# A quarter of each slab's low part: from a subtraction on GpSimd to an adding transfer

## Chip, cores, metric

The kernel runs on one core of a Trainium2 chip. The metric is the device time of one execution in microseconds.

## What is computed

Two transformer blocks in float32 over 512 tokens of width 1024, one after the other. The first has gated linear attention, differential attention and dilated attention, and two feed-forward layers with a convolution. The second has feed-forward layers with modulation computed from a condition, one of them over 256 context tokens too, attention with rotary positions, pooling, and a gated mixer. Nearly all of the work is products of activations with weights:

```python
def swiglu(h, w13, w2):
    a, b = jnp.split(h @ w13, 2, axis=-1)
    return (jax.nn.silu(a) * b) @ w2

def half_ffn(x, g, shift, scale, gate, w13, w2):
    return x + 0.5 * gate * swiglu(modulate(x, g, shift, scale), w13, w2)
```

## The kernel before

**Slabs.** All weights come from HBM as a stream of 299 slabs of 128 partitions by 2048 columns (1 MB). `PLAN` lists the stages in order: even_in, even_out, conv0 (34 slabs), odd_in0, odd_in1, odd_out, conv1 (34), ctx_ffn (34), ffn00 (34), a_in, ctx_kv, a_in2, a_out, ffn01 (34), ffn10 (34), c_in, c_out, ffn11 (34). `raw`, `whi` and `wlo` have two buffers each; slab s uses buffer s % 2.

**Precision.** A float32 product is made of three: high by high, high by low, low by high. So each slab is split. ACT copies `raw` to `whi`, rounded to fp32r, in two halves of 1024 columns (L1300 counts `whi_half`, L1302 counts `whi_done`). The low part is `wlo = raw - whi`. Its first 512 columns (`WPOOL`; 256 in ctx_ffn, from `pool_part`) are POOL's (L3072, counts `wlo_pool_done`), the other 512 of the first half and the second half are DVE's (L2047, L2052, the latter counts `wlo_done`). TensorE waits for all three counts before a slab (`slab_split`). SP waits for both low-part counts of slab s - 2 before it loads slab s into `raw`. The split of slab s + 2 begins when TensorE has finished slab s (`slab_done`), so it has the time of slab s + 1.

**Feed-forward stages.** Up slabs give a gate and a value chunk each; ACT and DVE make the product `stg`, ACT its high part `mid_hi` (L1481, counts `hi_done`) and POOL its low part `mid_lo` (L3119, counts `lo_done`). conv0 and conv1 have a convolution on ACT and DVE ahead of that. Down slabs add to the residual `x`. The last four slabs of a stage have 6 of 8 row chunks (`SHORT`: their split covers 1536 columns). In ctx_ffn a matmul has 256 tokens and a slab takes about half the time. In ffn01, ffn10 and ffn11 most up slabs are computed with seven instead of eight block products (`seven_products`); these runs have their own split by ACT and DVE, and the ordinary slab after each run is split by ACT in the run's last step (L1615, L1616).

**Halved norms.** Where a stage's norm follows four down slabs (`halved`), the first two slabs of the next stage are split ahead of time into `xhi` and `xlo` (`EXTRA`), and their products start on the first half of the tokens. ACT's squares, DVE's sums and TensorE's statistics matmul (L630) belong to the norm; the second half of the squares stands behind the split of the second extra slab on ACT.

**Order.** The order on each engine is the order in which the code is written; engines meet by semaphores alone. SP issues the stream, ACT the stream of modulation weights `mraw`, POOL nothing.

Of the kernel before, what the change touches and what calls it, by code (L numbers as in the profile page):

```python
# [25 lines left out]
F32 = mybir.dt.float32  # L26
F32R = mybir.dt.float32r
U32 = mybir.dt.uint32
ALU = mybir.AluOpType
# [248 lines left out]
def build(nc, w_rank, stream, mod_stream, c_rows, params, xT, ctxT, keep, k_even, k_odd, k_a, w_a2, pool_w, w_spT, b_sp, out):  # L278
# [3 lines left out]
    with ExitStack() as es:  # L282
# [105 lines left out]
        whi_half = sem("whi_half")  # L388
        wlo_done = sem("wlo_done")
        wlo_pool_done = sem("wlo_pool_done")  # L390
        slab_done = sem("slab_done")
        half_done = sem("half_done")
        stg_ready = sem("stg_ready")
# [888 lines left out]
        def _(act):  # L1282
# [10 lines left out]
            def split_next(s, i2=0, halves=(0, 1)):  # L1293

                if s + 2 < NSLAB:
                    mid, end = columns_of(s + 2)
                    act.wait_ge(raw_loaded[s % 2], 16 * ((s + 2) // 2 + 1) + 8 * i2)
                    act.wait_ge(slab_done, s + 1 + i2)
                    if 0 in halves:
                        A(whi[:, s % 2, 0:mid], raw[:, s % 2, 0:mid], ACT.Copy).then_inc(whi_half, 1)  # L1300
                    if 1 in halves:
                        A(whi[:, s % 2, mid:end], raw[:, s % 2, mid:end], ACT.Copy).then_inc(whi_done, 1)  # L1302

# [14 lines left out]
            def split_extra(s):  # L1318

                act.wait_ge(raw_loaded[s % 2], 16 * (s // 2 + 1))  # L1320
                A(w_hi(s)[:, 0:HW], raw[:, s % 2, 0:HW], ACT.Copy).then_inc(whi_half, 1)
                A(w_hi(s)[:, HW:], raw[:, s % 2, HW:], ACT.Copy).then_inc(whi_done, 1)

            def load_ln_exp():
# [240 lines left out]
            def ffn_seven(name):  # L1565
# [23 lines left out]
                def seven(run, k):  # L1589
# [16 lines left out]
                    if not last:  # L1606
                        act.wait_ge(str_sum, run.sums(k + 1, "Z"))
                        A(fhi[:, W_Z:W_Z + 512], zw[:, 0], ACT.Copy).then_inc(str_hi, 1)
                        act.wait_ge(str_prod, run.product(k, "Q5"))
                        A(whi[:, :, W_X:W_X + 512], xy, ACT.Copy).then_inc(str_hi, 1)  # L1610
                    else:
                        mid, end = columns_of(k + 1)
                        act.wait_ge(str_prod, run.product(k, "Q2"))
                        act.wait_ge(raw_loaded[(k + 1) % 2], 16 * ((k + 1) // 2 + 1))
                        A(whi[:, (k + 1) % 2, 0:mid], raw[:, (k + 1) % 2, 0:mid], ACT.Copy).then_inc(whi_half, 1)  # L1615
                        A(whi[:, (k + 1) % 2, mid:end], raw[:, (k + 1) % 2, mid:end], ACT.Copy).then_inc(whi_done, 1)  # L1616
                    act.wait_ge(str_block, run.block(k, "C21"))
                    act.wait_ge(stg_ready, n - 1)
# [1441 lines left out]
        def _(pool):  # L3060
# [5 lines left out]
                ins.then_inc(pool_step, 1)  # L3066
                pool.wait_ge(pool_step, step[0])

            def split_w(slot, half_at, done_at, wd):
                pool.wait_ge(whi_half, half_at)  # L3070
                pool.wait_ge(slab_done, done_at)
                G.tensor_tensor(wlo[:, slot, 0:wd], raw[:, slot, 0:wd], whi[:, slot, 0:wd].bitcast(F32), ALU.subtract)\  # L3072
                    .then_inc(wlo_pool_done, 1)

            def split_extra(s):
                pool.wait_ge(whi_half, s - 1)
                G.tensor_tensor(w_lo(s)[:, 0:WPOOL], raw[:, s % 2, 0:WPOOL], w_hi(s)[:, 0:WPOOL].bitcast(F32),
                                ALU.subtract).then_inc(wlo_pool_done, 1)

            def splits(s0, n):  # L3080

                if s0 + n - 1 + 2 in EXTRA:
                    n -= 2
                    assert s0 + n + 2 in EXTRA
                    splits(s0, n)
                    for s in range(s0 + n + 2, s0 + n + 4):
                        split_extra(s)
                    return
                loop = max(0, min(n, NSLAB - 2 - s0)) // 2
                if loop > 1:  # L3090
                    with pool.Fori(0, loop) as i:
                        for j in range(2):
                            split_w((s0 + j) % 2, s0 + j + 1 + 2 * i, s0 + j + 1 + 2 * i, pool_part(s0))
                else:
                    loop = 0
                for s in range(s0 + 2 * loop, s0 + n):
                    if s + 2 < NSLAB:
                        split_w(s % 2, s + 1, s + 1, pool_part(s))

            def split_h(name, T=S, first=0, count=8):  # L3100

# [6 lines left out]
            def ffn(name, T):  # L3108
                s0, n0 = slab_of(name), SPLIT[name][0]

                def up(s, c0, cnt, slot_mid):
                    with pool.Fori(0, cnt // 2) as i:
                        for j in range(2):
                            split_w((s + j) % 2, s + j + 1 + 2 * i, s + j + 1 + 2 * i, pool_part(s0))
                            pool.wait_ge(hi_done, n0 + c0 + j + 1 + 2 * i)
                            dst = mid_lo[:, slot_mid, bass.ds(2 * i + j, 1), 0:T]
                            if T == CTX:
                                dst = mid_hi[:, slot_mid, bass.ds(2 * i + j, 1), T:]
                            G.tensor_tensor(dst,  # L3119
                                            stg[:, (n0 + c0 + j) % 2, 0:T].unsqueeze(1),  # L3120
                                            mid_hi[:, slot_mid, bass.ds(2 * i + j, 1), 0:T].bitcast(F32),
                                            ALU.subtract).then_inc(lo_done, 1)

                up(s0, 0, 8, 0)
                up(s0 + 8, 8, 8, 1)
                splits(s0 + 16, 4)
                up(s0 + 20, 16, 6, 0)
                splits(s0 + 26, 4)
                splits(s0 + 30, 4)

            def ffn_seven(name):
                s0, n0 = slab_of(name), SPLIT[name][0]
                runs = [r for r in RUNS if r.name == name]
                in_run = {k for r in runs for k in r.slabs()}

                def split_after(s):
                    if s + 2 < NSLAB and s + 2 not in in_run:
                        split_w(s % 2, s + 1, s + 1, pool_part(s0))

                def mid_low(c):  # L3140
                    pool.wait_ge(hi_done, n0 + c + 1)
                    G.tensor_tensor(mid_of(c)[1], stg[:, (n0 + c) % 2, :], mid_of(c)[0].bitcast(F32), ALU.subtract)\
                        .then_inc(lo_done, 1)

                for s in range(s0, s0 + 30):
                    split_after(s)
                    if s < runs[0].k0:
                        mid_low(s - s0)
                splits(s0 + 30, 4)
# [5 lines left out]
            at = slice(HW, HW + WPOOL)  # L3155
            G.tensor_tensor(wlo[:, 1, at], raw[:, 1, at], whi[:, 1, at].bitcast(F32), ALU.subtract)\
                .then_inc(wlo_pool_done, 1)
            splits(slab_of("even_in"), 12)
            projections_taken(pool, "even_in")
            n0 = SPLIT["even"][0]  # L3160
# [243 lines left out]
```

## Time and profile before

| | |
|---|---|
| median of 3 runs | 3252.82 us (3251.89 to 3252.99) |
| profiled execution, its own time | 3251.52 us |
| its span | 3249.7 us |
| busy: PE, DVE, ACT, POOL | 3202.8, 2220.9, 1439.1, 584.8 us |
| moved from HBM | 397.41 MB, 123 GB/s over the span |

The span goes from the first to the last instruction. In a timeline row stand the start, the duration, the engine, the source line, the operation and its tiles; in brackets the time for which the engine was idle before it and what released it. "x2" after a row means two like instructions in one row. Matmuls overlap, so the distance between starts is the pace, not their durations.

### The profile page before, as it was taken

Reading aid. Unit: us, or ns where it says so; the run is one execution under the profiler, and the core shown is the slowest. Engines: PE = TensorE matmul, PEld = TensorE weight load, DVE = VectorE, ACT = ScalarE, POOL = GpSimd, SP = SyncE. Lnnn points to the kernel's source line nnn. Section 1 sums busy time; section 2 is a strip of 40 time slices with the busy share of each in tenths; the row PEclk is TensorE's granted clock in tenths of the full one; section 3 lists DMA queues with packets and bytes.
Section 4 is the critical chain, followed back from the end, with each engine's and each line's share of the span. In section 5 each row is a group of like instructions: output and inputs, shape, how many; then the busy total and the mean of one; then the engine's idle time right before and its main releaser. Section 6 shows DMA issues by size and latency. Waiting matters only on the chain.

```text
span 3249.7 us, 50815 instructions
## 1 busy us (share of the span) xinstructions
PE 3202.8 (99%) x18558; PEld 2795.1 (86%) x18558; DVE 2220.9 (68%) x3153; ACT 1439.1 (44%) x2323; POOL 584.8 (18%) x395
## 2 busy tenths in 40 slices
PE   8989999999999999999999999999999999999999
PEld 6769888888888887898888877999999999899998
DVE  6567777764478777777666776777678676368674
ACT  5464433363554333554222356454345344444352
POOL 1111222110112221432323122200021001111000
PEclk9999999999999999999999999999999999999999
DMA  4203444421224444455555420222232233222232
GB/s 156 78 33 111 142 162 155 169 97 61 91 92 156 155 161 162 175 187 188 197 203 207 182 89 27 91 104 91 95 126 87 96 117 117 98 84 91 104 112 96
DMA packets 70227, 402.19 MB, mean 124 GB/s; under 512 B 7680, under 2 KB 10384, under 8 KB 31632
## 3 DMA queue, kind: packets, MB, share of 16 engines
q1 hardware_dynamic: 46544, 317.80, 27.4%
q10 hardware_dynamic: 23488, 81.73, 7.2%
q8 instruction: 129, 2.11, 0.3%
q14 instruction: 66, 0.54, 0.1%
HBM read 397.41 MB, written 2.10 MB: 123 GB/s over the span
## 4 chain that ended last, share of the span: by engine, by line
PE 95%; DVE 2%; issue 1%; ACT 1%; DMA 0%; DVEq 0%; SPq 0%; ACTq 0%
PE banks L696 15%; PE banks L698 15%; PE banks L697 15%; PE banks L605 6%; PE banks L606 6%; PE banks L607 6%; PE banks L813 5%; PE banks L814 5%; PE banks L812 5%; PE banks L694 2%; PE banks L737 1%; PE banks L739 1%; PE banks L738 1%; PE banks L693 1%; PE banks L1103 1%
## 5 line engine op out<-in xcount | busy, mean ns | idle before, releaser
L3072 POOL TENSOR_TENSOR wlo<-raw,whi 128x512 fp32r<-128x512 f32 (+1 forms) x233 | 354.7, 1522 | 2254.1 <-ACT whi L1300 1696.4
L696 PE MATMUL banks<-h_hi,whi 128*128 128x512 f32 x1632 | 642.7, 394 | 2.1 <-DVE h_lo L3042 0.9
L697 PE MATMUL banks<-h_lo,whi 128*128 128x512 f32 x1632 | 635.9, 390 | 0.0
L698 PE MATMUL banks<-h_hi,wlo 128*128 128x512 f32 x1632 | 635.8, 390 | 0.0
L1300 ACT ACTIVATE whi<-raw 128x1024 fp32r<-128x1024 f32 (+1 forms) x224 | 234.7, 1048 | 492.5 <-PE banks L698 305.5
L2052 DVE TENSOR_TENSOR wlo<-raw,whi 128x1024 fp32r<-128x1024 f32 (+1 forms) x233 | 352.7, 1514 | 23.5 <-ACT whi L1302 23.4
L696 PEld LDWEIGHTS banks<-h_hi,whi 128*128 128x128 f32 x1632 | 306.6, 188 | 72.1 <-issue 7.8
L697 PEld LDWEIGHTS banks<-h_lo,whi 128*128 128x128 f32 x1632 | 306.8, 188 | 64.8 <-issue 2.2
L698 PEld LDWEIGHTS banks<-h_hi,wlo 128*128 128x128 f32 x1632 | 306.7, 188 | 64.3
L2391 DVE SCALAR_TENSOR_TENSOR banks<-mraw,crow 128x1024 f32<-128x1024 f32 x188 | 288.4, 1534 | 44.9 <-DMA mraw<-mod_stream 32.3
L2047 DVE TENSOR_TENSOR wlo<-raw,whi 128x512 fp32r<-128x512 f32 (+1 forms) x229 | 208.8, 912 | 101.1 <-ACT whi L1300 98.7
L696 PE MATMUL banks<-mid_hi,whi 128*128 128x512 f32 x576 | 225.4, 391 | 0.0
L697 PE MATMUL banks<-mid_lo,whi 128*128 128x512 f32 x576 | 225.1, 391 | 0.0
L698 PE MATMUL banks<-mid_hi,wlo 128*128 128x512 f32 x576 | 224.9, 390 | 0.0
L1302 ACT ACTIVATE whi<-raw 128x1024 fp32r<-128x1024 f32 (+1 forms) x224 | 222.2, 992 | 0.0
L812 PE MATMUL banks<-xhi,whi 128*128 128x256 f32 x768 | 217.3, 283 | 0.0
L813 PE MATMUL banks<-xlo,whi 128*128 128x256 f32 x768 | 217.3, 283 | 0.0
L814 PE MATMUL banks<-xhi,wlo 128*128 128x256 f32 x768 | 217.3, 283 | 0.0
L2188 DVE SCALAR_TENSOR_TENSOR x<-banks,gates,x 128x512 f32<-128x512 f32 x92 | 64.9, 747 | 204.9 <-PE banks L607 144.8
L605 PE MATMUL banks<-mid_hi,whi 128*128 128x512 f32 (+1 forms) x480 | 167.3, 349 | 0.0
L606 PE MATMUL banks<-mid_lo,whi 128*128 128x512 f32 (+1 forms) x480 | 166.4, 347 | 0.0
L607 PE MATMUL banks<-mid_hi,wlo 128*128 128x512 f32 (+1 forms) x480 | 166.4, 347 | 0.0
(420 smaller groups left out, 7464.6 us busy)
## 6 DMA issues: line engine op xcount, KB each, us to landing
raw<-stream SPq DMA_DIRECT2D x297, 1024.0 KB, 4.8
mraw<-mod_stream ACTq DMA_DIRECT2D x144, 512.0 KB, 3.4
x<-xT SPq DMA_DIRECT2D x8, 256.0 KB, 6.7
out<-x SPq DMA_DIRECT2D x8, 256.0 KB, 2.1
ka<-k_a ACTq DMA_DIRECT2D x1, 1600.0 KB, 6.7
ko<-k_odd ACTq DMA_DIRECT2D x1, 1152.0 KB, 5.2
raw<-stream SPq DMA_DIRECT2D x2, 512.0 KB, 5.9
crow<-c_rows ACTq DMA_DIRECT2D x1, 1024.0 KB, 4.8
```

The lines of the kernel that those rows point to most:

```text
L605: mm(o, hi, r_hi, start=first, stop=False)
L606: mm(o, hi, r_lo, start=False, stop=False)
L607: return mm(o, lo, r_hi, start=False, stop=end)
L696: mm(o, hi, a_hi[:, kc, 0:T], start=(kc == 0), stop=False)
L697: mm(o, hi, a_lo[:, kc, 0:T], start=False, stop=False)
L698: last = mm(o, lo, a_hi[:, kc, 0:T], start=False, stop=(kc == K - 1))
L812: mm(o, hi, b_hi, start=start and kc == 0, stop=False, skip_group_check=True)
L813: mm(o, hi, b_lo, start=False, stop=False, skip_group_check=True)
L814: last = mm(o, lo, b_hi, start=False, stop=stop and kc == 3, skip_group_check=True)
L2052: V.tensor_tensor(wlo[:, s % 2, w], raw[:, s % 2, w], whi[:, s % 2, w].bitcast(F32), ALU.subtract).then_inc(wlo_done, 1)
L2391: V.scalar_tensor_tensor(out=flat[3], in0=mraw[:, m % 2], scalar=1.0, in1=crow[:, w], op0=ALU.mult, op1=ALU.mult, accum_out=modT[:, bass.d ...
L3072: G.tensor_tensor(wlo[:, slot, 0:wd], raw[:, slot, 0:wd], whi[:, slot, 0:wd].bitcast(F32), ALU.subtract)\
```

## The change

POOL no longer subtracts. ACT writes the negated raw columns, rounded to fp32r, which are the negated high part, into the POOL quarter of `wlo`, between its two halves of `whi`. POOL issues a transfer that adds the raw columns onto that quarter, after `whi_done`, waits until it has landed, and then counts `wlo_pool_done` by itself. In the up slabs of conv0, conv1, ctx_ffn and ffn00 the wait for the landing stands behind the `mid_lo` subtraction. The split inside runs of seven products is as before, and so are the first two slabs. POOL's loops are written out.

```diff
@@ ACT, split_next
                     if 0 in halves:
                         A(whi[:, s % 2, 0:mid], raw[:, s % 2, 0:mid], ACT.Copy).then_inc(whi_half, 1)
+                        wd = pool_part(s)
+                        A(wlo[:, s % 2, 0:wd], raw[:, s % 2, 0:wd], ACT.Copy, scale=-1.0)
                     if 1 in halves:
                         A(whi[:, s % 2, mid:end], raw[:, s % 2, mid:end], ACT.Copy).then_inc(whi_done, 1)
@@ ACT, split_extra (the last step of a run of seven products likewise)
                 A(w_hi(s)[:, 0:HW], raw[:, s % 2, 0:HW], ACT.Copy).then_inc(whi_half, 1)
+                A(w_lo(s)[:, 0:WPOOL], raw[:, s % 2, 0:WPOOL], ACT.Copy, scale=-1.0)
                 A(w_hi(s)[:, HW:], raw[:, s % 2, HW:], ACT.Copy).then_inc(whi_done, 1)
@@ POOL
-            def split_w(slot, half_at, done_at, wd):
-                pool.wait_ge(whi_half, half_at)
-                pool.wait_ge(slab_done, done_at)
-                G.tensor_tensor(wlo[:, slot, 0:wd], raw[:, slot, 0:wd], whi[:, slot, 0:wd].bitcast(F32), ALU.subtract)\
-                    .then_inc(wlo_pool_done, 1)
+            def add_raw(s, dst, wd):
+
+                pool.wait_ge(whi_done, s + 1)
+                pool.dma_start(dst[:, 0:wd], raw[:, s % 2, 0:wd], accum_op=ALU.add).then_inc(wlo_added, 16)
+                added[0] += 1
+
+            def raw_added():
+
+                pool.wait_ge(wlo_added, 16 * added[0])
+                G.sem_inc(wlo_pool_done, 1)
+
+            def split_w(s):
+
+                add_raw(s, wlo[:, s % 2], pool_part(s - 2))
+                raw_added()
@@ POOL, ffn, up
-                    with pool.Fori(0, cnt // 2) as i:
-                        for j in range(2):
-                            split_w((s + j) % 2, s + j + 1 + 2 * i, s + j + 1 + 2 * i, pool_part(s0))
-                            pool.wait_ge(hi_done, n0 + c0 + j + 1 + 2 * i)
...
+                    for i in range(cnt):
+                        k = s + i + 2
+                        add_raw(k, wlo[:, k % 2], pool_part(s0))
+                        pool.wait_ge(hi_done, n0 + c0 + i + 1)
+                        dst = mid_lo[:, slot_mid, i, 0:T]
+                        if T == CTX:
+                            dst = mid_hi[:, slot_mid, i, T:]
+                        G.tensor_tensor(dst, stg[:, (n0 + c0 + i) % 2, 0:T], mid_hi[:, slot_mid, i, 0:T].bitcast(F32),
+                                        ALU.subtract).then_inc(lo_done, 1)
+                        raw_added()
```

POOL, from the end of even_out into conv0: the last slabs of even_out, the two extra slabs (xlo), then the first up slabs. Before, with the waits of each row:

```order
L3072 TENSOR_TENSOR wlo<-raw,whi 128x512 [waits slab_done,whi_half] x3
L3077 TENSOR_TENSOR xlo<-raw,xhi 128x512 [waits whi_half] x2
L3112 UNCONDITIONAL_BRANCH
L3112 ISA
L3072 TENSOR_TENSOR wlo<-raw,whi 128x512 [waits slab_done,whi_half]
L3115 REGISTER_ALU
L3119 ISA [waits hi_done]
L3119 TENSOR_TENSOR mid_lo<-stg,mid_hi 128x512
```

The same place of the changed kernel:

```order
L3080 DMA wlo<-raw 128x512 [waits whi_done]
L3080 DMA wlo<-raw 128x512 [waits wlo_added,whi_done] x2
L3080 DMA xlo<-raw 128x512 [waits wlo_added,whi_done] x2
L3080 DMA wlo<-raw 128x512 [waits wlo_added,whi_done]
L3125 TENSOR_TENSOR mid_lo<-stg,mid_hi 128x512 [waits hi_done]
L3080 DMA wlo<-raw 128x512 [waits wlo_added,whi_done]
```

Each subtraction has become a transfer that waits for `whi_done` instead of `whi_half`, and the wait for its landing (`wlo_added`, followed by the count of `wlo_pool_done`) has moved to the front of POOL's next transfer, behind `mid_lo` in the up slabs.

ACT, one up slab of conv0: convolution taps, split, a modulation transfer, Silu and the high part. Before:

```order
L1463 ACTIVATE cg<-banks,par 128x512 [waits stg_ready,slab_done]
L1465 ACTIVATE cv<-banks,par 128x512
L1300 ACTIVATE whi<-raw 128x1024 [waits slab_done,raw_loaded1]
L1302 ACTIVATE whi<-raw 128x1024
L1446 DMA mraw<-mod_stream 128x1024 [waits mod_col]
L1479 ACTIVATE sg<-cg 128x512 [waits tap_done]
L1481 ACTIVATE mid_hi<-stg 128x512 [waits stg_ready]
```

Of the changed kernel:

```order
L1467 ACTIVATE cg<-banks,par 128x512 [waits stg_ready,slab_done]
L1469 ACTIVATE cv<-banks,par 128x512
L1301 ACTIVATE whi<-raw 128x1024 [waits slab_done,raw_loaded1]
L1303 ACTIVATE wlo<-raw 128x512
L1305 ACTIVATE whi<-raw 128x1024
L1450 DMA mraw<-mod_stream 128x1024 [waits mod_col]
L1483 ACTIVATE sg<-cg 128x512 [waits tap_done]
L1485 ACTIVATE mid_hi<-stg 128x512 [waits stg_ready]
```

The second half of `whi`, and all that follows it, now stands behind the negated copy.

## Rows read from the trace of the kernel before

**Rows 1.** The page: busy time by engine, and the chain that ended last

```profile
PE 3202.8 (99%) x18558; PEld 2795.1 (86%) x18558; DVE 2220.9 (68%) x3153; ACT 1439.1 (44%) x2323; POOL 584.8 (18%) x395
...
PE 95%; DVE 2%; issue 1%; ACT 1%; DMA 0%; DVEq 0%; SPq 0%; ACTq 0%
```

**Rows 2.** Waits of TensorE: what for, us in total, times, longest

```profile
PE banks L912 <- DVE dW L2550: 10.1, 10, 2.4
...
PE banks L605 <- DVE h_lo L2102: 1.8, 1, 1.8
```

**Rows 3.** Timeline of ACT, two up slabs of conv0

```profile
508.91 0.78 ACT L1463 ACTIVATE cg<-banks,par 128x512 f32<-128x512 f32 x1 [8.81 <-PE banks L698]
...
511.20 1.05 ACT L1302 ACTIVATE whi<-raw 128x1024 fp32r<-128x1024 f32 x1
...
519.79 0.78 ACT L1463 ACTIVATE cg<-banks,par 128x512 f32<-128x512 f32 x1 [4.09 <-PE banks L698]
```

**Rows 4.** Timeline of ctx_ffn: ACT, POOL, and TensorE's first matmuls of two slabs

```profile
1380.90 1.05 ACT L1302 ACTIVATE whi<-raw 128x1024 fp32r<-128x1024 f32 x1
...
1383.31 0.89 POOL L3119 TENSOR_TENSOR mid_hi<-stg,mid_hi 128x256 f32 x1 [1.13 <-ACT mid_hi L1481]
...
1379.11 0.40 PE L690 MATMUL banks<-mid_lo,whi 128*128 128x512 f32 x1
...
1384.67 0.39 PE L690 MATMUL banks<-mid_lo,whi 128*128 128x512 f32 x1
```

**Rows 5.** Timeline, first ordinary slab after a run (ffn01): ACT, TensorE

```profile
2179.45 1.04 ACT L1616 ACTIVATE whi<-raw 128x1024 fp32r<-128x1024 f32 x1
...
2182.71 0.47 PE L605 MATMUL banks<-mid_hi,whi 128*128 128x512 f32 x1
```

**Rows 6.** Timeline, third slab of ffn01, after a halved norm: ACT, TensorE

```profile
2074.47 1.05 ACT L1302 ACTIVATE whi<-raw 128x1024 fp32r<-128x1024 f32 x1
...
2078.59 0.40 PE L696 MATMUL banks<-h_hi,whi 128*128 128x512 f32 x1
```

**Rows 7.** Groups by line and shape: POOL's subtraction (us busy, mean ns)

```profile
L3072 POOL TENSOR_TENSOR wlo<-raw,whi 128x512 fp32r<-128x512 f32 x199 | 310.2, 1559 | 2155.9 <-ACT whi L1300 1598.2 <-ACT whi L1615 557.7
...
L3072 POOL TENSOR_TENSOR wlo<-raw,whi 128x256 fp32r<-128x256 f32 x34 | 44.5, 1309 | 98.1 <-ACT whi L1300 98.1
```

**Rows 8.** Timeline of DVE: second half beside POOL's part, and without

```profile
489.25 2.02 DVE L2052 TENSOR_TENSOR wlo<-raw,whi 128x1024 fp32r<-128x1024 f32 x1 [0.21 <-ACT whi L1302]
...
513.22 1.22 DVE L2052 TENSOR_TENSOR wlo<-raw,whi 128x1024 fp32r<-128x1024 f32 x1
```

**Rows 9.** Timeline of ACT: a copy of 512 columns and what follows

```profile
616.02 0.61 ACT L1302 ACTIVATE whi<-raw 128x512 fp32r<-128x512 f32 x1
616.54 0.61 ACT L1316 ACTIVATE ss<-x 128x512 f32<-128x512 f32 x1
```

**Rows 10.** Transfers of the page: queue, count, KB each, median us to landing

```profile
raw<-stream SPq DMA_DIRECT2D x297, 1024.0 KB, 4.8
...
x<-xT SPq DMA_DIRECT2D x8, 256.0 KB, 6.7
out<-x SPq DMA_DIRECT2D x8, 256.0 KB, 2.1
```

**Rows 11.** Timeline, first slabs of conv0: POOL, and TensorE's third slab

```profile
303.25 1.42 POOL L3119 TENSOR_TENSOR mid_lo<-stg,mid_hi 128x512 f32 x1 [3.21 <-ACT mid_hi L1481]
...
301.88 0.47 PE L696 MATMUL banks<-h_hi,whi 128*128 128x512 f32 x1
```

**Rows 12.** Timeline, down slabs before odd_in0: DVE, then ACT

```profile
624.95 1.79 DVE L2052 TENSOR_TENSOR wlo<-raw,whi 128x512 fp32r<-128x512 f32 x1
...
624.17 0.62 ACT L1302 ACTIVATE whi<-raw 128x512 fp32r<-128x512 f32 x1
...
631.81 1.04 ACT L1321 ACTIVATE xhi<-raw 128x1024 fp32r<-128x1024 f32 x1
...
636.53 0.47 ACT L1332 ACTIVATE rstd<-banks,par 128x256 f32<-128x256 f32 x1 [2.12 <-PE banks L630]
```

More of the change, by code:

```diff
@@ L390, in build @@
         wlo_pool_done = sem("wlo_pool_done")
+        wlo_added = sem("wlo_added")
         slab_done = sem("slab_done")
@@ L1615, in seven @@
                         A(whi[:, (k + 1) % 2, 0:mid], raw[:, (k + 1) % 2, 0:mid], ACT.Copy).then_inc(whi_half, 1)
+                        wd = pool_part(k)
+                        A(wlo[:, (k + 1) % 2, 0:wd], raw[:, (k + 1) % 2, 0:wd], ACT.Copy, scale=-1.0)
                         A(whi[:, (k + 1) % 2, mid:end], raw[:, (k + 1) % 2, mid:end], ACT.Copy).then_inc(whi_done, 1)
@@ L3067, in link @@
                 pool.wait_ge(pool_step, step[0])
-            def split_w(slot, half_at, done_at, wd):
-                pool.wait_ge(whi_half, half_at)
-                pool.wait_ge(slab_done, done_at)
-                G.tensor_tensor(wlo[:, slot, 0:wd], raw[:, slot, 0:wd], whi[:, slot, 0:wd].bitcast(F32), ALU.subtract)\
-                    .then_inc(wlo_pool_done, 1)
+            added = [0]
+            def add_raw(s, dst, wd):
[8 more added lines that the diff above has]
+                raw_added()
             def split_extra(s):
-                pool.wait_ge(whi_half, s - 1)
-                G.tensor_tensor(w_lo(s)[:, 0:WPOOL], raw[:, s % 2, 0:WPOOL], w_hi(s)[:, 0:WPOOL].bitcast(F32),
-                                ALU.subtract).then_inc(wlo_pool_done, 1)
+                add_raw(s, w_lo(s), WPOOL)
+                raw_added()
             def splits(s0, n):
[L3082 to L3091, printed above, removed]
-                        for j in range(2):
[L3093 to L3098, printed above, removed]
+                for s in range(s0, s0 + n):
+                    if s + 2 in EXTRA:
+                        split_extra(s + 2)
+                    elif s + 2 < NSLAB:
+                        split_w(s + 2)
             def split_h(name, T=S, first=0, count=8):
@@ L3111, in up @@
                 def up(s, c0, cnt, slot_mid):
-                    with pool.Fori(0, cnt // 2) as i:
-                        for j in range(2):
-                            split_w((s + j) % 2, s + j + 1 + 2 * i, s + j + 1 + 2 * i, pool_part(s0))
-                            pool.wait_ge(hi_done, n0 + c0 + j + 1 + 2 * i)
[L3116 to L3122, printed above, removed]
+                    for i in range(cnt):
[7 more added lines that the diff above has]
+                                        ALU.subtract).then_inc(lo_done, 1)
+                        raw_added()
                 up(s0, 0, 8, 0)
@@ L3137, in split_after @@
                     if s + 2 < NSLAB and s + 2 not in in_run:
-                        split_w(s % 2, s + 1, s + 1, pool_part(s0))
+                        split_w(s + 2)
                 def mid_low(c):
@@ L3157, in _ @@
                 .then_inc(wlo_pool_done, 1)
+            pool.wait_ge(wlo_pool_done, 2)
             splits(slab_of("even_in"), 12)
```

## Prediction

> **What bounds the kernel now.** I read the page's busy times and its chain first. TensorE is busy 99% of the span and carries 95% of the chain that ended last [rows 1]. So nothing that leaves another engine idle can save time; a change can only let TensorE run earlier at one of its few waits, or make it wait. The view of waits, for TensorE alone, shows how few these are: the largest, in the attention stage, is 10.1 us in total, and none is a wait for a slab's low part [rows 2]. The question is therefore only how much slack each slab's low part has before TensorE takes it, and whether the new way of making a quarter of it fits.
>
> I read the slack from the timeline: the end of the second whi half on ACT, against the first matmul of that slab.
> - Ordinary slab, conv0: TensorE ends one slab at 508.9 and the next at 519.8 (ACT's cg starts at once), 10.88 us. whi ends at 512.25, so 3.3 us are used and 7.5 us are left [rows 3]. Elsewhere there is less on ACT ahead of whi, so more is left.
> - ctx_ffn: matmuls have half the tokens, a slab takes 5.56 us (1379.11 to 1384.67). whi ends at 1381.95: 2.7 us left [rows 4].
> - First ordinary slab after a run of seven-product slabs: whi ends at 2180.49, TensorE starts at 2182.71: 2.2 us left [rows 5].
> - Third slab after a halved norm (ffn01): whi ends 2075.52, TensorE starts 2078.59: 3.1 us left [rows 6].
>
> **The change, part by part.**
> *Removed:* 233 subtractions on POOL, 199 of 512 columns at 1559 ns and 34 of 256 at 1309 ns [rows 7]. POOL wasn't what TensorE waited for. One side effect: DVE's 128x1024 low part takes 2.02 us beside POOL's and 1.22 us without [rows 8], so DVE's three quarters become up to 0.8 us earlier. They are now the last part of each slab, but TensorE's wait on them is nil, so it is worth nothing by itself.
>
> *Added on ACT:* a negated copy between the two whi halves. A 512-column copy next to another takes 0.52 us from start to start (616.02 to 616.54) [rows 9]; for 256 columns I take 0.33. ACT is 44% busy, so the 233 copies (some 115 us) fit; but whi_done, which stands behind them, comes 0.52 us later, 0.33 in ctx_ffn.
>
> *Added on POOL:* the transfer. It now waits for whi_done, not whi_half, and POOL then waits for its landing before it counts wlo_pool_done. Call D the time from whi_done to that count. The trace has no transfer issued by POOL and none that adds. The nearest rows: 256 KB out in 2.1 us, 256 KB in 6.7 (at the crowded start), 1024 KB in 4.8 [rows 10]. Bounds: D from 2.1, if it costs what the quiet 256 KB does, to 6.7. Ours moves 256 KB but has to read two sources, 768 KB of traffic; between 2.1 us for 256 and 4.8 for 1024 that is 3.9. With POOL's issue and its waking and counting, I take **D = 4.5 us**, and 5.0 in ctx_ffn, where the queues are half busy.
>
> The Trainium skill (DMA: Bandwidth & Descriptors, "Anatomy of one DMA — SWDGE (gpsimd) path") gives such a transfer a fixed 2.0 us plus bytes over 436 GB/s; for 256 KB that is 2.6 us, and by it the sum below would be some 22 us. No run here shows it yet; it states nothing for an adding transfer.
>
> *Sum over the places where D + the copy exceeds the slack:*
> 1. ctx_ffn, 30 slabs: the stall is 5.0 + 0.33 - 2.72 = 2.6 us, but once per two slabs, since the slab after a stalled one has its own split done meanwhile: 1.3, with filling 1.25 each: 37. Its last four slabs have six chunks instead of eight, some 4.2 us: another 7. Together **44**.
> 2. Nine ends of seven-product runs: 4.5 + 0.52 - 2.22 = 2.8 each: **25**.
> 3. Third slabs after halved norms and a_in2, seven places: 4.5 + 0.52 - 3.07 = 1.95, less some 0.7 where head statistics stand first (three): **12**.
> 4. conv0 and conv1, third slab: here the order on POOL decides. In `up`, `raw_added` stands behind the mid_lo subtraction. For chunk 0 that one ends at 303.25 + 1.42 = 304.67, while TensorE starts slab 2 at 301.88 [rows 11]. Before, POOL's part was counted ahead of it. Now it comes 0.5 later still: 3.3 each: **7**. In ctx_ffn, the tightest of the others, mid_lo ends at 1384.20, 0.5 us before the slab is wanted [rows 4], so it hides behind the transfer.
> 5. Loads. SP refills raw after the later of the two low-part counts: before, DVE's (624.95 + 1.79 = 626.74), plus 4.8 us: 631.6, and ACT's split into xhi starts at 631.81, at once [rows 12]. Now whi_done 624.8 + 0.52 + 4.5 = 629.8, landing 634.7: 2.9 later. Squares 6 and 7 stand behind that split on ACT, their sums on DVE, and TensorE's statistics matmul waits for those (it released ACT at 636.53). Four such phases with short down slabs and odd_out, 2.8 each: **14**.
> Sum: 44 + 25 + 12 + 7 + 14 = 102 us. Made against the profiled execution of 3251.5 us (span 3249.7), 1.3 us under the median of 3252.8; that stands for the median too. Predicted: 3252.8 + 101 = **3354 us**, 3.1% slower.
>
> In ordinary slabs (7.5 us and more) 5.0 us hide; if D passed 7 that cover would be gone and each would pay half the excess.
>
> **Rivals.**
> *Short transfer.* D of 2.1 to 3.3. Then ctx_ffn hardly stalls. At D = 2.6 (the page's figure falls here): runs 9 x 0.9, conv 7, loads 5 x 1.0, ctx_ffn 2: 22 us, 3275. At 2.1: 3266. For it: the 2.1 us row. Against: nothing in that row reads its destination.
> *Long transfer.* The adding unit, not the queue, sets the pace: D over 6.2. At 6.7 each of the 22 quiet places costs 2.2 more and ctx_ffn 1.7 x 17 more: 180 us, 3433. At 9 the conv slabs pay (3.3 + 0.5 + 9 - 10.9)/2 each as well: 3550 to 3600.
> *Not slower.* The transfer lands within the smallest slack: D + 0.52 under 2.2, so D under 1.7. It decides alone, since 1, 2, 3 and 5 all vanish. The relief of DVE gives back at most TensorE's waits on h_lo, 1.8 us in the one row [rows 2]; conv keeps its 7. Result 3252.8 + 7 - 2 = 3258, within 0.2%. Against: D would be under every transfer row.
> The Trainium skill (SBUF — State Buffer, "Who interferes with whom") says that a DVE instruction with two SBUF inputs contends with GpSimd's reads; the trace agrees, 2.02 against 1.22 us.
>
> **How the numbers follow.** About 0.2% (6.5 us) is what a measurement of this kernel can tell from no change. Forecast (D 3.3 to 6.2, 3300 to 3415): 0.62. Short: 0.20. Long: 0.14. Not slower: 0.04, of which 0.03 within 0.2% and 0.01 faster; slower is 0.96. Each us of D is worth 39 us (22 places and half of 34 slabs), so the bounds 2.1 and 6.7 give 3266 and 3433. The range is 3275 to 3440: it cuts the end of the short case and all but the mildest long ones.
>
> **What the changed kernel's profile would show.** TensorE's waits: a new group on wlo, released by the POOL queue's DMA, about 80 us in total, most of it between 1305 and 1500 us of the old time scale; a gap of about 2.8 us after each run; about 3.3 us at the third slab of conv0 and conv1, released by POOL, not by the transfer; in ordinary ffn slabs none. ACT busy 115 us longer, DVE up to 100 us less. The queue listing gives the time to landing: near 4 us or my D is wrong. I am wrong if TensorE stalls in slabs of 10.88 us (D too small), if ctx_ffn keeps 5.56 us per slab (D too large), or if waits appear at the attention stages.

## The result and the profile after

The changed kernel takes 3348.05 us (median of 4 runs, 3344.24 to 3352.24) against 3252.36 us (4 runs): a ratio of 1.0298, with a 95% interval of 1.0286 to 1.031. It is 3.0% slower. Its profiled execution took 3344.41 us, 92.9 us more than that of before, and its 298 slab lengths (from one count of `slab_done` to the next) are 92.7 us longer in sum.

From the page of the changed kernel, the lines that answer to [rows 1], [rows 7], [rows 8] and [rows 10]: the busy times, the chain by engine, three groups, and the transfers.

```profile
PE 3224.0 (96%) x18558; PEld 2801.7 (84%) x18558; DVE 2094.9 (63%) x3153; ACT 1558.5 (47%) x2572; POOL 402.7 (12%) x395
...
PE 85%; DMA 5%; ACT 4%; issue 3%; DVE 2%; ACTq 0%; DVEq 0%; SPq 0%; POOL 0%; POOLq 0%
...
L3080 POOL DMA_DIRECT2D wlo<-raw x233 | 202.9, 871 | 2556.8 <-ACT whi L1305 1993.1
...
L2058 DVE TENSOR_TENSOR wlo<-raw,whi 128x1024 fp32r<-128x1024 f32 (+1 forms) x233 | 268.1, 1151 | 99.9 <-ACT whi L1305 99.1
...
wlo<-raw POOLq DMA_DIRECT2D x199, 256.0 KB, 3.3
wlo<-raw POOLq DMA_DIRECT2D x34, 128.0 KB, 3.0
xlo<-raw POOLq DMA_DIRECT2D x16, 256.0 KB, 6.8
```

There are 249 transfers, 233 into `wlo` and 16 into `xlo`; the prediction counted the 233. TensorE falls from 99% to 96% of the span. DVE is 126 us less busy and POOL 182 us less, and none of that is time saved. On the chain TensorE has 85% instead of 95%, and a transfer that was not there has come in. Issuing one costs POOL 0.87 us; it lands 3.3 us after its issue, and twice as late where it goes to `xlo`.

TensorE's waits in the changed kernel (engine, tiles and line; who released them; us in total, times, longest), to be laid beside [rows 2]:

```profile
PE banks L606 <- POOLq L3086: 18.2, 11, 3.9
PE banks L606 <- issue: 12.7, 6, 2.3
...
PE banks L738 <- POOLq L3086: 9.2, 6, 2.5
...
PE banks L697 <- POOLq L3086: 9.1, 7, 1.9
PE banks L687 <- POOLq L3086: 7.4, 7, 2.3
PE banks L697 <- issue: 6.2, 4, 1.8
PE banks L691 <- POOLq L3086: 5.5, 11, 0.8
```

L3086 is POOL's count behind the landing. Its five largest groups hold 49.4 us: L606 where a slab begins with half of its tokens (halved phases, run ends), L738 in pairs of projection slabs, L697 in ordinary slabs, L687 and L691 in ctx_ffn. With the other rows on it and the six of 12.7 us named "issue" it is about 64 us, and up to 71 with the remaining "issue" rows on weights; the prediction said about 80. The six named "issue" are the same wait at the ends of runs: POOL's count leaves no row of an instruction, so the view doesn't always find the releaser. A timeline of the changed kernel shows one of them, the place of [rows 5]:

```profile
2236.66 1.04 ACT L1622 ACTIVATE whi<-raw 128x1024 fp32r<-128x1024 f32 x1
...
2237.73 1.23 DVE L2058 TENSOR_TENSOR wlo<-raw,whi 128x1024 fp32r<-128x1024 f32 x1
2238.13 0.89 POOL L3080 DMA_DIRECT2D wlo<-raw  x1 [54.78 <-ACT whi L1622]
...
2241.71 0.47 PE L606 MATMUL banks<-mid_hi,whi 128*128 128x512 f32 x1 [2.26 <-issue]
2241.72 0.33 SPq L569 DMA_DIRECT2D raw<-stream  x1
```

whi is done at 2237.70, DVE's part at 2238.96. The transfer is issued at 2238.13, and TensorE and SP's next load both start at 2241.7, 4.0 us after whi: 3.8 us to POOL's count and 0.2 to TensorE's first matmul. SP starting at the same moment is what names the releaser, since both wait for `wlo_pool_done`. TensorE has idled 2.26 us where before 2.2 us lay between the end of whi and its start.

The same stretch of the split, in the third slab of conv0 (place of [rows 11]):

```profile
303.03 1.05 ACT L1305 ACTIVATE whi<-raw 128x1024 fp32r<-128x1024 f32 x1
...
304.38 0.85 POOL L3080 DMA_DIRECT2D wlo<-raw  x1 [30.04 <-ACT whi L1305]
...
307.10 1.52 POOL L3125 TENSOR_TENSOR mid_lo<-stg,mid_hi 128x512 fp32r<-128x512 f32 x1 [1.86 <-ACT mid_hi L1485]
...
307.84 0.52 PE L697 MATMUL banks<-h_hi,whi 128*128 128x512 f32 x1 [1.90 <-POOLq L3086]
```

Here `raw_added` stands behind `mid_lo` in the code, yet TensorE starts at 307.84, while that subtraction runs until 308.62. POOL's count didn't wait for its end. What TensorE waited for is the landing, 3.6 us after whi_done at 304.09.

It waited 1.90 us, but the slab is 3.6 us longer than before. The rest is TensorE's clock, which the prediction has no term for. Windows over TensorE (us, busy, granted clock, share of the DMA engines, GB/s):

```profile
306.00:308.00 2.00, 0.16 (x1) 1.00 0.64 109
308.00:310.00 2.00, 2.00 (x6) 0.53 0.45 106
310.00:312.00 2.00, 2.00 (x7) 0.62 0.99 420
```

Behind the wait the granted clock is 0.53 and 0.62, near its level of 1.2 GHz. That takes 0.94 and 0.76 us from these two windows, 1.7 us. conv1's third slab shows the same, a wait of 1.9 us and 3.6 us lost. Over the whole span the mean granted clock is 0.995 against 0.997; as an estimate, some 7 us of the 93 are the clock's, if TensorE was busy while it was low.

Where the 92.7 us are, by the lengths of the slabs in both traces, beside the prediction's terms:

| place | predicted | slab lengths |
|---|---|---|
| ctx_ffn | 44 | 18.4 |
| nine run ends | 25 | 18.9 |
| third slabs after halved norms, a_in2 | 12 | 7.3 (five places; c_in's stands under pairs) |
| third slab of conv0, conv1 | 7 | 7.2 |
| phases of halved norms, late loads | 14 | 23.8 (six; those of even_out and a_out, 1.2 each, are in the rest) |
| slab pairs of projections | not seen | 11.2 (six places) |
| the rest | 0 | 5.9 |

### The profile page after: what moved, and what is told of

Read it like the earlier page. It is cut to its first block, busy times and chain, and to the rows that moved or that the text cites. A ratio compares the mean times of both kernels' runs of the same rounds, so it can differ in the third digit from the quotient of the medians.

```text
span 3342.6 us, 50524 instructions
## 1 busy us (share of the span) xinstructions
PE 3224.0 (96%) x18558; PEld 2801.7 (84%) x18558; DVE 2094.9 (63%) x3153; ACT 1558.5 (47%) x2572; POOL 402.7 (12%) x395
## 4 chain that ended last, share of the span: by engine, by line
PE 85%; DMA 5%; ACT 4%; issue 3%; DVE 2%; ACTq 0%; DVEq 0%; SPq 0%; POOL 0%; POOLq 0%
PE banks L697 15%; PE banks L698 15%; PE banks L699 15%; PE banks L606 5%; PE banks L608 5%; PE banks L607 5%; PE banks L814 5%; PE banks L815 5%; PE banks L813 5%; DMA wlo<-raw 4%; DMA raw<-stream 1%; PE banks L695 1%; ACT whi L1305 1%; PE banks L738 1%; PE banks L740 1%
## 5 line engine op out<-in xcount | busy, mean ns | idle before, releaser
L697 PE MATMUL banks<-h_hi,whi 128*128 128x512 f32 x1632 | 644.4, 395 | 11.7 <-POOLq L3086 9.1
L3080 POOL DMA_DIRECT2D wlo<-raw x233 | 202.9, 871 | 2556.8 <-ACT whi L1305 1993.1
L697 PEld LDWEIGHTS banks<-h_hi,whi 128*128 128x128 f32 x1632 | 307.9, 189 | 83.7 <-issue 19.2
L2058 DVE TENSOR_TENSOR wlo<-raw,whi 128x1024 fp32r<-128x1024 f32 (+1 forms) x233 | 268.1, 1151 | 99.9 <-ACT whi L1305 99.1
L2053 DVE TENSOR_TENSOR wlo<-raw,whi 128x512 fp32r<-128x512 f32 (+1 forms) x229 | 168.6, 736 | 115.9 <-ACT whi L1301 113.2
L697 PE MATMUL banks<-mid_hi,whi 128*128 128x512 f32 x576 | 225.1, 391 | 5.1 <-issue 5.1
L606 PE MATMUL banks<-mid_hi,whi 128*128 128x512 f32 (+1 forms) x480 | 167.6, 349 | 13.1 <-POOLq L3086 6.7
```

The source lines that it names most:

```text
L606: mm(o, hi, r_hi, start=first, stop=False)
L697: mm(o, hi, a_hi[:, kc, 0:T], start=(kc == 0), stop=False)
L2058: V.tensor_tensor(wlo[:, s % 2, w], raw[:, s % 2, w], whi[:, s % 2, w].bitcast(F32), ALU.subtract).then_inc(wlo_done, 1)
```

## The experiments

Theory A: each transfer is a chain of latency, D = 3.65 us from whi_done to POOL's count, and it costs what it exceeds the slack of its place, nothing elsewhere. Rival B: ScalarE's extra copy and the later start are the price, not the transfer. Rival C: the traffic of the 249 transfers slows the raw loads or the engines wherever it falls. Rival D: POOL's order decides, its count behind `mid_lo`, and in the halved phases the traffic.

D is taken from the counts of `whi_done` and `wlo_pool_done` of the same slab in each trace.

**subtract_late.** The negated copy and the wait for `whi_done` stay, but POOL subtracts.

```diff
                 pool.wait_ge(whi_done, s + 1)
-                pool.dma_start(dst[:, 0:wd], raw[:, s % 2, 0:wd], accum_op=ALU.add).then_inc(wlo_added, 16)
-                added[0] += 1
+                G.tensor_tensor(dst[:, 0:wd], raw[:, s % 2, 0:wd], w_hi(s)[:, 0:wd].bitcast(F32), ALU.subtract)\
+                    .then_inc(wlo_pool_done, 1)
```

> ScalarE's negated copy stays and POOL still starts only after the second whi half (and counts the low part in the same places of its order), but POOL makes the low part by its subtraction (1.56 us) instead of a transfer. Theory A (the price is the transfer's latency of 3.6 us, set against each place's slack): D falls to some 1.7 us, under the smallest slack of 2.2 us, less the copy's 0.5: only the third slabs of conv0 and conv1 (order on POOL) keep some 3 us each, so 3255 to 3262 us. Rival B (the copy on ScalarE and the later start are the price): it stays near 3348 us.

Measured: 3282.32 us (3277.24 to 3290.05), 30.9 over before. The direction is A's, but both numbers missed. The timeline at the first run end of ffn01 says why:

```profile
2198.56 1.23 DVE L2058 TENSOR_TENSOR wlo<-raw,whi 128x1024 fp32r<-128x1024 f32 x1
2198.61 2.31 POOL L3080 TENSOR_TENSOR wlo<-raw,whi 128x512 fp32r<-128x512 f32 x1 [54.43 <-ACT whi L1622]
...
2201.13 0.47 PE L606 MATMUL banks<-mid_hi,whi 128*128 128x512 f32 x1 [0.85 <-issue]
```

I had taken 1.56 us for POOL's subtraction [rows 7]. Started after whi_done it begins 0.05 us behind DVE's second part, which keeps its 1.23 us, and takes 2.31 us. D is 2.4 us, and TensorE waits 0.85. So a later start costs POOL's subtraction 31 us too. Rival B holds that much, and the other two thirds of the loss are the transfer's own.

**early_issue.** The transfer waits for a count of its own behind the negated copy.

```diff
-                        A(wlo[:, s % 2, 0:wd], raw[:, s % 2, 0:wd], ACT.Copy, scale=-1.0)
+                        A(wlo[:, s % 2, 0:wd], raw[:, s % 2, 0:wd], ACT.Copy, scale=-1.0).then_inc(negated, 1)
...
-                pool.wait_ge(whi_done, s + 1)
+                pool.wait_ge(negated, added[0] + 1)
```

> The transfer is issued when the negated copy is done, not when the second whi half is: some 0.8 to 0.95 us earlier, all else as in the changed kernel. Theory A: each quiet place gives back up to 0.9 us (nine ends of runs, third slabs, pairs: some 25 places) and ctx_ffn 0.45 in each of 34 slabs, as far as it was stalled there (18 us in all): together 25 to 35 us less, 3313 to 3325 us. Rival C (the price is contention of 233 extra transfers with the raw loads, whenever they start): no change within 5 us of 3348.

Measured: 3321.41 us (3317.29 to 3323.42), 26.6 less than the changed kernel. By slab lengths the nine run ends cost 11.7 us instead of 18.9, 0.8 each, as A has it. The third slabs of conv0 and conv1 cost 2.7 instead of 7.2, but that isn't 0.9 us of transfer each. TensorE's wait fell by 0.6, from 1.90 to 1.27, and the clock stayed up, which gives back the other 1.7. Why the wait fell by 0.6 and not by 0.9, a timeline shows:

```profile
306.86 0.63 ACT L1486 ACTIVATE mid_hi<-stg 128x512 fp32r<-128x512 f32 x1 [1.78 <-DVE stg L2460]
307.57 1.55 POOL L3126 TENSOR_TENSOR mid_lo<-stg,mid_hi 128x512 fp32r<-128x512 f32 x1 [2.81 <-ACT mid_hi L1486]
307.69 0.47 PE L698 MATMUL banks<-h_hi,whi 128*128 128x512 f32 x1 [1.27 <-POOLq L3087]
```

The transfer had landed at 307.20, 2.63 us after whi_done; POOL's count came at 307.55, right behind the end of mid_hi at 307.49. In the code the count stands behind POOL's wait for `hi_done`, and that wait holds it, though the subtraction that follows doesn't. In the changed kernel mid_hi is done 2.9 us after whi_done too, and the landing at 3.6 hides it. The count comes at 2.98 in copy_first and plain_copy as well, whatever the landing.

ctx_ffn still costs 16.2 of 18.4. The next run takes that up.

**copy_first.** In addition the negated copy stands ahead of the first whi half.

```diff
-                        A(whi[:, s % 2, 0:mid], raw[:, s % 2, 0:mid], ACT.Copy).then_inc(whi_half, 1)
                         wd = pool_part(s)
                         A(wlo[:, s % 2, 0:wd], raw[:, s % 2, 0:wd], ACT.Copy, scale=-1.0).then_inc(negated, 1)
+                        A(whi[:, s % 2, 0:mid], raw[:, s % 2, 0:mid], ACT.Copy).then_inc(whi_half, 1)
```

> As early_issue, but ScalarE makes the negated copy ahead of the first whi half, so the transfer starts about 1.0 us earlier still (1.9 to 2.1 us ahead of the changed kernel's). Theory A: where the load of raw is long done the count comes 1 us earlier: the nine run ends fall from 1.2 to 1.4 us each to 0.2 to 0.4, third slabs and pairs to near nothing, 15 us together; the halved phases and ctx_ffn, where the transfer meets a raw load and took longer when it was issued earlier, keep most of theirs: 3298 to 3310 us. Rival (the landing slides with the start everywhere): 3270 to 3290. Rival (whi_done comes no earlier and binds as well): 3315 to 3325.

Measured: 3307.97 us (3303.28 to 3312.53). The run ends now cost 3.6 us in all, ctx_ffn 21.3. The rows on ctx_ffn's transfers, in the pages of early_issue and then of copy_first:

```profile
wlo<-raw POOLq DMA_DIRECT2D x34, 128.0 KB, 4.1
```

```profile
wlo<-raw POOLq DMA_DIRECT2D x34, 128.0 KB, 5.4
```

Issued about 1 and 2 us earlier, they take 1.1 and 2.4 us longer than the 3.0 of the changed kernel: the earlier start falls into the 1 MB load of the other buffer, and the count comes at nearly the same time as before (median D 3.4 in the changed kernel, 3.2 and 3.6 here). In one slab of copy_first that load is issued at 1458.77 and the transfer at 1459.13; in a slab of the changed kernel they stand at 1459.55 and 1462.97. In a quiet place the copy moved to the front is a repair; beside a load it is none. The version is still 1.7% slower than before.

**two_halves.** The same bytes in two transfers, one after the other.

```diff
-                pool.dma_start(dst[:, 0:wd], raw[:, s % 2, 0:wd], accum_op=ALU.add).then_inc(wlo_added, 16)
-                added[0] += 1
+                for a in (0, wd // 2):
+                    if a:
+                        pool.wait_ge(wlo_added, 16 * added[0])
+                    pool.dma_start(dst[:, a:a + wd // 2], raw[:, s % 2, a:a + wd // 2], accum_op=ALU.add)\
+                        .then_inc(wlo_added, 16)
+                    added[0] += 1
```

> The same bytes in two transfers of half the columns, the second issued after the first has landed, so D is about 3 us longer (6.6). Theory A: 22 quiet places and the pairs pay 3 us more each (some 28 x 3 = 84), ctx_ffn 1.3 to 1.5 more in 34 slabs (48), and slabs of 10.88 us still nothing: 3450 to 3510 us, and ordinary conv slabs keep their 10.88 us. Rival C (bandwidth: bytes count, not latency): within 20 us of 3348.

Measured: 3597.62 us (3593.47 to 3605.5), 250 over the changed kernel: C is out as the account of these bytes, and A's number is far too low. D is 6.0 to 6.4 at quiet places, as meant, but the cost at a run end is 5.8 to 7.3 us, where 2.1 + 2.5 were to be expected. First the row of cores, then windows over TensorE at the first run end of ffn01 (us, busy, granted clock, share of the DMA engines, GB/s):

```profile
core 0: 3597.3 us, clock 0.968
```

```profile
2412.00:2416.00 4.00, 3.11 (x8) 0.57 0.55 144
2416.00:2420.00 4.00, 4.00 (x19) 1.00 0.51 158
```

```profile
2412.89 0.77 PE L606 MATMUL banks<-mid_hi,whi 128*128 128x512 f32 x1 [4.83 <-DVE mx_lo L2330]
...
2416.42 0.39 PE L606 MATMUL banks<-mid_hi,whi 128*128 128x512 f32 x1
```

After idling 4.83 us TensorE comes back at a granted clock near 0.5, its level of 1.2 GHz: nine steps from matmul to matmul take 3.53 us (2412.89 to 2416.42) where at 0.225 each they take 2.0, 1.5 us more. Over the span the mean clock is 0.968 against 0.997; as an estimate, 0.029 of 3597 us, some 104 us if TensorE was busy while it was low, is the clock's. The rest is longer D at more places: slabs of 10.88 us in ffn00 that had slack for 3.65 have none for 7 to 11 (their counts came that late where the transfers met loads). So what was expected of slabs of 10.88 us, that they lose nothing, holds for nearly all of conv0 and conv1 and fails in ffn00, where eleven lose 0.4 to 1.9 us.

**plain_copy** and **count_first.** count_first moves `raw_added` ahead of the wait for `hi_done`. plain_copy takes `accum_op` out, so it leaves out the addition. What was expected of it speaks of count_first's order, but the kernel that ran has the order of the changed kernel and differs from that one in `accum_op` alone; so it is compared with the changed kernel. First count_first's edit, then plain_copy's:

```diff
                         add_raw(k, wlo[:, k % 2], pool_part(s0))
+                        raw_added()
                         pool.wait_ge(hi_done, n0 + c0 + i + 1)
...
-                        raw_added()
```

```diff
-                pool.dma_start(dst[:, 0:wd], raw[:, s % 2, 0:wd], accum_op=ALU.add).then_inc(wlo_added, 16)
+                pool.dma_start(dst[:, 0:wd], raw[:, s % 2, 0:wd]).then_inc(wlo_added, 16)
```

> In the ffn stages' up slabs POOL waits for the transfer and counts it before it subtracts mid_lo, not behind it. By term 4 (order on POOL decides the third slab of conv0 and conv1) these two slabs get back their 3.6 us each, less what the transfer itself is then late, some 1.5: 2 to 6 us less, 3342 to 3346. Rival: mid_lo is now late in ctx_ffn's short slabs and the stage loses more than the two slabs give, 3348 to 3365.

> count_first's order, and the transfer overwrites the low part with the raw columns instead of adding to it; it leaves the addition out. If adding is what makes the landing 3.3 us rather than 2.1 (256 KB out), D falls by 1 us or more and the time by 25 to 40 us against count_first, to some 3310. If POOL's own issue path sets it, the landing stays within 0.3 us and the time within 8 us of count_first's.

Measured: count_first 3345.21 us (3342.95 to 3347.65), plain_copy 3293.4 (3292.67 to 3295.38). In count_first the third slab of conv0 lost 3.6 us, exactly as in the changed kernel, and TensorE's wait there is the same:

```profile
307.39 0.47 PE L697 MATMUL banks<-h_hi,whi 128*128 128x512 f32 x1 [1.90 <-POOLq L3086]
```

The count comes 3.61 us after whi_done with either order. conv1's third slab lost 2.0 us instead of 3.6, but not by the order: ctx_subtract and halved_subtract, which leave that slab's order as it was, show 2.0 too, and POOL's count comes 1.77 us after TensorE is ready in all of them. The 1.6 us between are the clock, which fell there in one trace and not in the others. The time is within 3 us of the changed kernel's and the intervals of the ratios overlap, so neither of the two numbers expected is shown. Rival D's first half falls for the changed kernel; by early_issue it is next in line, 0.6 us behind the landing. The rows on plain_copy's transfers:

```profile
L3080 POOL DMA_DIRECT2D wlo<-raw x233 | 127.4, 547 | 2580.5 <-ACT whi L1305 2015.2
...
wlo<-raw POOLq DMA_DIRECT2D x199, 256.0 KB, 2.3
wlo<-raw POOLq DMA_DIRECT2D x34, 128.0 KB, 2.2
```

Adding costs 1.0 us of the landing (3.3 against 2.3) and 0.32 us of POOL's issue (0.87 against 0.55). That 1.0 us of D is worth 55 us of time against the changed kernel, more than the 25 to 40 expected.

The Trainium skill (DMA: Bandwidth & Descriptors, "Anatomy of one DMA — SWDGE (gpsimd) path") gives 2.0 us plus bytes over 436 GB/s, by which 256 KB would take an estimated 2.6 us. The plain copy's 2.3 us is under it and the adding one's 3.3 us over it.

**ctx_subtract, halved_subtract, tight_subtract.** All three put POOL's subtraction of before back for a set of slabs, without the negated copy, and leave the transfer in all others.

```diff
+SUBTRACTED = ...   # ctx_ffn's slabs; or the four slabs of each halved phase; or all tight places
...
+                        if s + 2 not in SUBTRACTED:
+                            wd = pool_part(s)
+                            A(wlo[:, s % 2, 0:wd], raw[:, s % 2, 0:wd], ACT.Copy, scale=-1.0)
...
+                if s in SUBTRACTED:
+                    pool.wait_ge(whi_half, s - 1)
+                    if s - 1 not in SUBTRACTED:
+                        pool.wait_ge(wlo_pool_done, s)
+                    if s not in EXTRA:
+                        pool.wait_ge(slab_done, s - 1)
+                    G.tensor_tensor(dst[:, 0:wd], raw[:, s % 2, 0:wd], w_hi(s)[:, 0:wd].bitcast(F32), ALU.subtract)\
+                        .then_inc(wlo_pool_done, 1)
+                    return
```

> Only ctx_ffn's slabs go back to POOL's subtraction. Theory A by the slab lengths of the two traces: ctx_ffn lost 18.4 us, so 3328 to 3332 us. The prediction's own term for it was 44 us, by which it would be 3304.

> In the phases of the five halved norms, the four slabs after the first two have their low part made by POOL's subtraction as before the change; everywhere else the transfer. Theory A (the late landing delays the next raw load there and with it the split into xhi, the squares and the statistics): the lengths of these slabs return to those of before, some 20 to 25 us less, 3323 to 3330 us. Rival D (the raw loads there are slow from the transfers' traffic alone, not from their start): under 8 us less.

> POOL's subtraction of before in the places where the slack was read as too small: all of ctx_ffn, the first slab after each of nine runs, the third slabs after halved norms, a_in2's, the four slabs of each halved phase, and the second slabs of six pairs. Some 150 ordinary slabs keep the copy and the transfer. Theory A (only places with slack under D pay): 3252 to 3262 us, conv0's and conv1's third slab counted in or not. Rival C (every transfer costs something): 150 slabs keep two thirds of the loss, 3300 to 3315 us.

Measured: ctx_subtract 3325.13 us (3324.01 to 3327.52), 22.9 less than the changed kernel; the stage itself keeps 1.2 of its 18.4 us. The total is 3 us under the 3328 to 3332 expected; in its trace conv1's third slab alone is 1.6 us shorter, by the clock. halved_subtract 3322.95 us (3314.4 to 3328.19), 25.1 less: the edit takes in all eight halved phases, not five, and their slabs give back 25.3 of 26.3 us; only conv1's first slab stays 1.5 us longer. tight_subtract 3256.33 us (11 runs, 3252.89 to 3259.67), ratio 1.0017 with an interval of 1.0008 to 1.0026. It still has 159 transfers:

```profile
wlo<-raw POOLq DMA_DIRECT2D x159, 256.0 KB, 3.3
```

Its waits of TensorE are those of a kernel that doesn't know of the transfer:

```profile
PE banks L919 <- DVE dW L2565: 10.4, 11, 2.4
PE banks L612 <- DVE u_lo L2617: 9.6, 1, 9.6
```

So 90 subtractions of 249 (74 for `wlo`, all 16 for `xlo`) bring back 92 of the 96 us. The other 159 transfers, with D at 3.65 in them too, can cost no more than what is left, 3.8 us by the medians and 2.6 to 8.5 by the interval. The list of tight places is thereby nearly complete. Three slabs stay longer by over a microsecond (in even_out, odd_in0 and a_in, 1.6, 1.3 and 2.2 us) and their cause wasn't followed up. One of conv1 is 3.5 us shorter, where in the trace of before the granted clock had been 0.60 and 0.55 over 8 us.

**traffic_beside.** Every slab by subtraction, and behind each an adding transfer that nobody waits for.

```diff
+SUBTRACTED = set(range(2, NSLAB))
...
+                        pool.wait_ge(wlo_added, 16 * added[0])
+                        pool.dma_start(idle[:, 0:min(wd, 448)], kp[:, 0:min(wd, 448)], accum_op=ALU.add).then_inc(wlo_added, 16)
```

> No slab's low part comes by transfer or negated copy: POOL subtracts everywhere, as before. Behind each subtraction POOL issues an adding transfer of 448 columns (256 in ctx_ffn) from a table of constants into a tile of its own, which only the next such issue waits for. So the traffic, POOL's issue time and the queues' load of the change are there, without anyone waiting for a landing. Theory A (the latency of the chain is the price): at most 8 us over before, 3252 to 3260. Rival C (the traffic slows the raw loads or the engines, wherever it falls): 20 us or more over before.

Measured: 3252.34 us (10 runs) against 3250.91, ratio 1.0006 with an interval of 0.9997 to 1.0016. Its transfers are like those of the change, and land as late:

```profile
idle<-kp POOLq DMA_DIRECT2D x215, 224.0 KB, 3.3
idle<-kp POOLq DMA_DIRECT2D x34, 128.0 KB, 2.6
```

Traffic, queue and POOL's issue time together, with 224 KB where the change has 256, cost nothing that can be measured (1.4 us by the medians). Rival C is out as a cause by itself. Two things of the change aren't in it, the negated copy and the split's own tiles as source and destination; tight_subtract's 159 transfers have both, and they cost 8.5 us at most.

## Why the prediction was right, and where it wasn't

**What bounds the kernel** and the way of reckoning stood the test: TensorE's slack in each kind of slab, against a chain of latency. The forecast of 3354 us is 6 us over 3348. That is better than its terms deserve. Terms 1 to 3 were 36 us too large; term 5, the pairs and the rest brought 27 us more than forecast. So the near agreement of the sum is luck, while direction and order of size rest on the mechanism. (The terms add up to 102; the prediction added 101.)

**D was over-sized.** Predicted 4.5 us (5.0 in ctx_ffn). It measured 3.6 to 3.8 in quiet slabs and 3.0 to 4.3 in most of ctx_ffn. The landing was put at 3.9 from 768 KB of traffic between two rows [rows 10]; it is 3.3, of which 1.0 is the addition (plain_copy). POOL's waking before the issue (0.3) and its count behind the landing (0.05) are the other 0.35.

**Term 1, ctx_ffn, 44 us, measured 18.4.** The mechanism was right, down to its rhythm: slabs are stalled every second time, by 0.5 to 1.1 us, since a stalled slab gives the next one's split its time. The size was D: with 3.1 + 0.33 against 2.72 the term gives 0.7 per stalled slab, which is what the trace has.

**Term 2, run ends, 25 us, measured 18.9.** Six at 2.1 to 2.3 and three at 1.9 to 2.0 instead of 2.8 each: D again. At the six, subtract_late (D 2.4, 0.9 each) and the changed kernel (D 3.65, 2.2 each) differ by as much in cost as in D, as the term says.

**Term 3, 12 us, measured 7.3** in five of the places: D.

**Term 4, conv0 and conv1, 7 us, measured 7.2, for another reason and by luck.** The step "here the order on POOL decides" failed. POOL's count overtook the running `mid_lo`, and count_first, with the order turned round, lost the same 3.6 us in conv0. The landing decides: whi_done is 1.86 us ahead of TensorE there and D is 3.6, so TensorE waits 1.9 us, not 3.3. The other 1.7 us in each of the two slabs are the clock behind the wait, for which the prediction has no term. What POOL's order does do is less than the term says: its count waits for mid_hi, 2.9 us after whi_done, not for the end of mid_lo. That sets the wait (1.27 us) once the landing is earlier, as in early_issue and plain_copy.

**Term 5, late loads, 14 us, measured 23.8.** The shift of 2.9 us came out, by another sum. A timeline of the changed kernel, the phase of [rows 12]:

```profile
636.72 9.59 SPq L569 DMA_DIRECT2D raw<-stream  x2
637.17 0.86 POOL L3080 DMA_DIRECT2D xlo<-raw  x1 [3.15 <-DMA wlo<-raw]
...
642.75 1.06 ACT L1324 ACTIVATE xhi<-raw 128x1024 fp32r<-128x1024 f32 x1 [4.05 <-DMA raw<-stream]
...
646.28 0.86 POOL L3080 DMA_DIRECT2D xlo<-raw  x1 [8.25 <-DMA xlo<-raw]
646.63 0.70 PE L631 MATMUL banks<-ss,kp 128*128 128x256 f32 x2 [1.11 <-DVE ss L2082]
```

whi_done is at 632.87, the load starts at 636.72 and ACT's split of it at 642.75: 6.0 us for a load that takes 4.8, beside an `xlo` transfer that is issued at 637.17 and whose count comes at 645.8. The term had D too large and the load too short, and counted each phase once. The phase from conv0 to odd_in0 loses at three slabs (1.9, 1.4 and 2.1 us). halved_subtract gives 25.1 us of this back, so the place and the size are shown. How much is the shared transfer time, how much the late start, and how much a clock that falls behind such a wait (0.60, 0.55 and 0.51 in windows at conv1's first slab) isn't: traffic_beside had such traffic at these places at no cost, but there the loads weren't late.

**The miss: pairs.** The projections of even_in, odd_in and c_in take two slabs together (`slab_pair`), and need the second half-way through the first. So it is wanted half a slab's time sooner than at the end of a slab, the only place where the prediction read the slack. It cost 9.2 us of waits at L738 and 11.2 in slab lengths (c_in's third slab included). The prediction said itself that waits at the attention stages would make it wrong; in this they did.

**The rivals.** D is between the forecast's bounds of 3.3 and 6.2. The short case would have been 3275 by my terms at 2.6; plain_copy, with D 2.65 at the run ends, took 3293. The long case's 3433 at 6.7 was badly under-priced: two_halves has D near 6.1 and takes 3598. "Each us of D is worth 39 us" was the weakest sentence: it is 55 us between 2.65 and 3.65, and some 100 per us from there to 6.1. The loss is convex in D, for more places come under water, and after long waits the clock falls as well. Nothing of the relief of DVE, 126 us of busy time, came back.

## What to carry to other kernels

A step that is moved from an engine to a transfer is priced by its latency against the slack of each place, not by the engine time that it frees: list the kinds of place (ends of runs, short slabs, pairs, phases with other splits, what refills the buffer), and put the transfer only where the slack is wider than D; there 159 of them cost 3.8 us in all (8.5 at most). Issue it from the earliest thing that it needs, and look what else is in the queues then. When two chains end nearly together, an agreement in size doesn't name the cause: turn the order round and look, and check that the wait itself, not only the length of the stage, has the size: here half of the loss in a slab was the clock after the wait.

## What the runs showed of the hardware

- A transfer from SBUF to SBUF issued by POOL: 256 KB land in 2.3 us, with adding in 3.3; 128 KB in 2.2 and 3.0. POOL is busy 0.55 and 0.87 us with the issue. The sixteen adding ones into `xlo`, beside loads of 1 MB, took 6.8 us (median), and one such load 6.0 instead of 4.8.
- POOL's wait and count can pass a subtraction that still runs: 307.70 against its end at 308.62. They don't pass the wait in front of that subtraction: in early_issue, copy_first and plain_copy the count came 0.06 us after `hi_done`, though the transfer had landed 0.35 to 1.3 us before.
- POOL's subtraction of 512 columns took 2.31 us when it began 0.05 us behind DVE's of 1024, which took 1.23 (subtract_late), and 1.56 us on average before [rows 7]. Where POOL's was first, DVE's took 2.02 [rows 8].
- The clock after a short wait isn't certain. At the same run end of ffn11, after the same wait, the changed kernel's slab took 13.26 us and count_first's 14.87. Windows of the first, then of the second:

```profile
3114.00:3116.00 2.00, 1.67 (x7) 1.00 0.38 66
3116.00:3118.00 2.00, 2.00 (x10) 1.00 0.88 369
```

```profile
3108.00:3110.00 2.00, 0.37 (x2) 1.00 0.49 83
3110.00:3112.00 2.00, 2.00 (x7) 0.53 0.61 164
3112.00:3114.00 2.00, 2.00 (x7) 0.61 0.99 368
```

  In the second the granted clock is 0.53 and 0.61 for 4 us behind a gap of about 2 us, and 1.00 in the first. halved_subtract has four such slabs of 14.8 to 14.9 us. A wait of 2 us can so cost 3.8, and what decides it is left open. In the changed kernel's four executions the mean granted clock is 0.995, 0.991, 0.991 and 0.993, and the two of 0.991 are the two longest, 3352 us against 3344.
